# The opening of a two-block transformer kernel: modulation of the first norm in four 512-column pieces on TensorE, x loaded first, the tiles of the first two weight blocks taken by fours

## The chip, the cores and the metric

The kernel runs on one core of one Trainium2 chip. The core has TensorE (matrix products, called PE in the profile; its weight loads are PEld), VectorE (DVE), ScalarE (ACT), GpSimd (POOL) and SyncE (SP), the last of which issues most of the DMAs. The engines run side by side and meet only at semaphores. The metric is the device time of one execution in microseconds (us), lower is better. The kernel before takes 2187.24 us, the median of 3 runs (2186.17 to 2190.41).

## The reference

Two transformer blocks run one after the other on 512 tokens of width 1024. Only the start matters here:

```
mods = silu(c) @ w_ada + b_ada          # 9 groups of 1024: shift and scale of the first norm are groups 0 and 1
h    = x * rsqrt(mean(x*x) + eps) * g_ffn1 * (1 + mods[1]) + mods[0]
x    = x + gate * ffn(h)                # gate/up products, silu, product, down products
```

Later, block two needs a table of relative position biases: 8 heads, 640 distances each, spread over 128 partitions. Its rows are made in the opening and written to DRAM ("bias rows").

## The kernel before

**Layout.** Activations lie transposed, [128 partitions, 8 tiles of the width, 512 tokens]. Each fp32 weight and activation is split into a rounded part and a rest (`w_hi`/`w_lo`, `act_hi`/`act_lo`), and each product is three fast matmuls (hi·hi, hi·lo, lo·hi). All weights stream through two buffers `raw[0]`, `raw[1]` as 176 blocks of 1 MB (8 tiles x 256 columns). ScalarE makes `w_hi`, VectorE `w_lo`, and TensorE runs `block_fm`: 8 tiles x 2 halves x 3 = 48 matmuls a block. Nothing reorders instructions: each engine has one hand-written order, and a waiting instruction holds all behind it on its engine.

**The opening.** SP issues the bias table's small inputs (`rel`, half of `selector`), x (2 MB), six `ada_slot` and two `ada_raw` loads (w_ada groups 0 and 1, 1 MB each, with the identity among them), weight blocks 0 and 1, and after the bias rows are copied their 8 writes to DRAM. Loads of one queue land in the order of their issue. ScalarE squares x in two buffers in turn (`square`), GpSimd adds the squares up in `sumsq`, and between the squares ScalarE copies all 8 bias rows out of PSUM (`bias_rows`). VectorE forms the modulation: for each of 16 row tiles of w_ada one pass over 1024 columns into `ada_acc` (`ada_first_block`: 2 `tensor_scalar`, 14 `scalar_tensor_tensor`). TensorE then sums `ada_acc` over the partitions with 8 one-column matmuls a group (`ada_columns`), after which VectorE has `mods` and `gains` for all 8 tiles and starts the normed tiles (`prenorm`). The w_hi/w_lo of block 0 are made in halves (`first_low`), those of block 1 in quarters on ScalarE and GpSimd (`second_hi`, L1802). TensorE waits for `act_ready` tile by tile in the loop of the first ffn. `keep_warm` is filler: 128-column matmuls on ones and zeros. Groups 2 to 8 of the modulation are formed on VectorE during the ffn (`ada_block`), which the change leaves alone but for the place of the first blocks.

A plain fp32 matmul (the bias rows, all one-column sums, the filler) shows as two MATMUL records, a fast one as one.

Of the kernel before, what the change touches and what calls it, by code (L numbers as in the profile page):

```python
# [23 lines left out]
P = 128  # L24
# [26 lines left out]
ADA_FIRST = 8  # L51
WARM = 3
START = 2
XPRE_NORM = 6
# [61 lines left out]
def build(nc, ten):  # L116
    ctx = ExitStack()
    with ctx:
# [21 lines left out]
        with ExitStack() as s:  # L140
            ada_slots = [alloc(s, f"ada_slot{b}", [P, 2, D]) for b in range(4)]
        with ExitStack() as s:
            tail_gain, tail_sq = alloc(s, "tail_gain", [P, DT, S]), alloc(s, "tail_sq", [P, 4, S])
# [6 lines left out]
        with ExitStack() as s:  # L150
            ada_slots += [alloc(s, f"ada_slot{b}", [P, 2, D]) for b in (4, 5)]
# [30 lines left out]
        with ExitStack() as s:  # L182
            selector = alloc(s, "selector", [97, NDIST])
            rel = alloc(s, "rel", [97, 8])
            relb = alloc(s, "relb", [97, 8, P])
            biasrow = [alloc(s, f"biasrow{h}", [P, NDIST]) for h in range(8)]
        with ExitStack() as s:
            hid_hi, hid_lo = alloc(s, "hid_hi", [P, 8, S], F32R), alloc(s, "hid_lo", [P, 8, S], F32R)
            y = alloc(s, "y", [P, DT, S])
            with ExitStack() as t:  # L190
# [79 lines left out]
        ada_slots += ada_raw  # L270
        assert len(ada_slots) == ADA_FIRST
# [14 lines left out]
        ada_first_in = [sem(f"ada_first_in{b}") for b in range(ADA_FIRST)]  # L286
# [22 lines left out]
        first_hi, second_quarter = sem("first_hi"), sem("second_quarter")  # L309
        relb_ready, brow_sum, brow_copied = sem("relb_ready"), sem("brow_sum"), sem("brow_copied")  # L310
# [173 lines left out]
        def _(sp):  # L484
# [19 lines left out]
            def load_first(b):  # L504
                sp.dma_start(ada_slots[b][:].rearrange("p u n -> p (u n)"),
                             ten["ada"][b * BLOCK:(b + 1) * BLOCK].rearrange("(p n) -> p n", p=P)) \
                    .then_inc(ada_first_in[b], 16)


            for u in range(2):  # L510
                sp.dma_start(rel[64 * u:64 * u + 32, :], ten["rel"]).then_inc(rel_in, 16)
            sp.dma_start(selector[64:97, :], ten["selector"]).then_inc(sel_in, 16)
# [3 lines left out]
            sp.dma_start(ident, ten["consts"][:, 0:P]).then_inc(ident_in, 16)  # L516
            for b in range(2, ADA_FIRST):
                load_first(b)
# [5 lines left out]
            next_load(1, 0)  # L524
            next_ada(ADA_FIRST, 0)
            next_ada(ADA_FIRST + 1, 1)
            next_load(1, 1)
# [31 lines left out]
        def _(pe):  # L559
# [66 lines left out]
            def keep_warm(n):  # L626

                for _ in range(n):
                    mm(ps[:, 6, 0:P], ones[:], zeros[:, 0:P])
# [7 lines left out]
            def begin_stats(blocks=NT):  # L637
# [3 lines left out]
                pe.wait_ge(sumsq_step, 5 * (norms[0] + 1))  # L641
                add_columns(sumsq, blocks)

            def begin_stats_alone():
# [3 lines left out]
                for t in range(6):  # L648
                    pe.wait_ge(sq_ready, DT * nn + t + 1)
# [4 lines left out]
            def end_sums(blocks=NT):  # L654

                nn = norms[0]
                pe.wait_ge(sq_ready, DT * nn + DT - 1)
                add_columns(square[0], blocks)
                pe.wait_ge(sq_ready, DT * nn + DT)
# [17 lines left out]
            def begin_two_stats():  # L677

                mm(ps[:, 4, 0:2 * NT], zeros[:, 0:P], ones[:, 0:2 * NT], True, False)
                pe.wait_ge(sumsq_step, 5 * (norms[0] + 1))  # L680
# [5 lines left out]
            def two_stats():  # L686

                nn = norms[0]
                for e in range(2):
                    pe.wait_ge(sq_ready, DT * nn + DT - 1 + e)  # L690
# [12 lines left out]
            def begin_three_stats():  # L703

                mm(ps[:, 4, 0:3 * NT], zeros[:, 0:P], ones[:, 0:3 * NT], True, False)
                pe.wait_ge(sumsq_step, 5 * (norms[0] + 1))
# [7 lines left out]
            def three_stats():  # L714

                nn = norms[0]
                for e in range(2):
                    pe.wait_ge(sq_ready, DT * nn + DT - 1 + e)
# [35 lines left out]
            def ada_columns(g):  # L754

                pe.wait_ge(ada_step, DT * (g + 1))
                for j in range(DT):
                    last = mm(ps[:, 7, g * DT + j:g * DT + j + 1], ada_acc[g % 2][:, j * P:j * P + P],
                              ones[:, 0:1])
                last.then_inc(ada_sum, 1)  # L760
# [2267 lines left out]
```

## Time and profile before

| what | value |
|---|---|
| median of 3 runs | 2187.24 us |
| the profiled execution's own time | 2191.94 us |
| its span, first to last instruction | 2190.2 us |
| TensorE busy in the span | 2134.2 us, 97% |
| first matmul of weight block 0 | 42.01 us |
| silu of block 0 / of block 1 (each follows the block's last matmul) | 54.99 / 65.87 us |
| VectorE, ScalarE, GpSimd busy | 1165.1, 722.7, 43.1 us |

The rows below come from that one execution. "Busy" of TensorE counts overlapping records, so prices per matmul are taken from start to start over a run of equal ones. A row of the timeline gives the start, the duration of the merged run, the engine, line, operation, output<-inputs, form, count, and in brackets the idle time before and what ended it. PEclk is the clock granted to TensorE: 1.00 is 2.4 GHz and 0.50 is 1.2 GHz.

### The profile page before, as it was taken

How to read it: one execution, taken by the hardware profiler on the slowest of the kernel's cores; microseconds unless marked ns; L12 is line 12 of the kernel's file. 1: busy time of each engine (PE TensorE's matmuls, PEld its weight loads, DVE VectorE, ACT ScalarE, POOL GpSimd, SP SyncE). 2: the span in 40 equal slices, each digit the busy share in tenths (PEclk: the TensorE clock that was granted, in tenths of full speed). 3: DMA queues.
4: the chain of work that ended last, by engine and by line, in shares of the span. 5: the costliest groups of instructions: out<-in, count | busy, mean ns of one | idle time of the engine just before them, and what ended most of it. 6: DMA issues, size and time to landing. Idle time of an engine off the chain costs nothing.

```text
span 2190.2 us, 27763 instructions
## 1 busy us (share of the span) xinstructions
PE 2134.2 (97%) x10910; PEld 1755.5 (80%) x10910; DVE 1165.1 (53%) x1890; ACT 722.7 (33%) x1087; POOL 43.1 (2%) x30
## 2 busy tenths in 40 slices
PE   7999999999999999999999999998999999999998
PEld 6888888788887778788888887776688887888887
DVE  7666765644326765533333477775565455333335
ACT  4222212322323662331221344555443432212123
POOL 2000000000000000000000000000030000000000
PEclk9999999999999999999999999998999989999999
DMA  9655453222222112222222223310133122222222
GB/s 361 226 198 186 164 216 107 96 96 96 96 96 77 40 59 81 92 91 101 96 96 96 96 97 116 116 40 20 41 114 135 39 79 76 96 96 96 96 96 77
DMA packets 36447, 235.09 MB, mean 107 GB/s; under 512 B 4422, under 2 KB 6726, under 8 KB 8840
## 3 DMA queue, kind: packets, MB, share of 16 engines
q1 hardware_dynamic: 34988, 230.53, 29.5%
q10 hardware_dynamic: 1372, 3.37, 0.4%
q8 instruction: 59, 0.97, 0.2%
q14 instruction: 28, 0.23, 0.0%
HBM read 229.16 MB, written 4.72 MB: 107 GB/s over the span
## 4 chain that ended last, share of the span: by engine, by line
PE 91%; DVE 5%; ACT 2%; issue 1%; POOL 1%; DMA 0%; SPq 0%; DVEq 0%; ACTq 0%; POOLq 0%
PE ps L563 89%; PE ps L930 2%; ACT w_hi L1307 1%; DVE ada_acc L2043 1%; DVE w_lo L1862 1%; POOL x L1815 0%; DMA ada_slot<-in_ada 0%; DVE act_lo L1919 0%; DVE normed L1931 0%; ACT square L1307 0%; ACT pt L1307 0%; ACT L1307 0%; POOL sumsq L1811 0%; ACT act_hi L1307 0%; DVE act L1931 0%
## 5 line engine op out<-in xcount | busy, mean ns | idle before, releaser
L563 PE MATMUL ps<-act_hi,w_hi 128*128 128x512 f32 x1816 | 719.7, 396 | 10.0 <-DVE w_lo L1862 4.7
L563 PE MATMUL ps<-act_lo,w_hi 128*128 128x512 f32 x1816 | 710.1, 391 | 0.0
L563 PE MATMUL ps<-act_hi,w_lo 128*128 128x512 f32 x1816 | 709.7, 391 | 0.0
L1307 ACT ACTIVATE w_hi<-raw 128x2048 fp32r<-128x2048 f32 (+4 forms) x205 | 340.2, 1661 | 308.5 <-PE ps L563 299.6
L563 PEld LDWEIGHTS ps<-act_hi,w_hi 128*128 128x128 f32 x1816 | 342.6, 189 | 91.8 <-issue 11.7
L1862 DVE TENSOR_TENSOR w_lo<-raw,w_hi 128x2048 fp32r<-128x2048 f32 x163 | 373.5, 2292 | 69.3 <-ACT w_hi L1307 67.3
L563 PEld LDWEIGHTS ps<-act_hi,w_lo 128*128 128x128 f32 x1816 | 342.6, 189 | 72.3
L563 PEld LDWEIGHTS ps<-act_lo,w_hi 128*128 128x128 f32 x1816 | 342.8, 189 | 69.7 <-issue 1.0
L563 PE MATMUL ps<-hid_hi,w_hi 128*128 128x512 f32 (+1 forms) x680 | 260.4, 383 | 1.7 <-DVE hid_lo L2266 1.7
L563 PE MATMUL ps<-hid_lo,w_hi 128*128 128x512 f32 (+1 forms) x680 | 259.5, 382 | 0.0
L563 PE MATMUL ps<-hid_hi,w_lo 128*128 128x512 f32 (+1 forms) x680 | 259.5, 382 | 0.0
L2164 DVE TENSOR_TENSOR prod<-silu,ps 128x512 f32<-128x512 f32 x66 | 45.4, 687 | 352.3 <-ACT silu L1307 352.3
L1307 ACT ACTIVATE silu<-ps 128x512 f32<-128x512 f32 x66 | 39.5, 598 | 532.9 <-PE ps L563 532.9
L563 PEld LDWEIGHTS ps<-hid_hi,w_hi 128*128 128x128 f32 x680 | 127.7, 188 | 26.9 <-issue 1.9
L563 PEld LDWEIGHTS ps<-hid_hi,w_lo 128*128 128x128 f32 x680 | 127.7, 188 | 24.6
L563 PEld LDWEIGHTS ps<-hid_lo,w_hi 128*128 128x128 f32 x680 | 127.8, 188 | 24.5
L1307 ACT ACTIVATE pt<-ps 128x512 f32<-128x512 f32 (+5 forms) x84 | 48.2, 574 | 95.0 <-PE ps L930 95.0
L1980 DVE SCALAR_TENSOR_TENSOR x<-ps,gains,x 128x512 f32 (+1 forms) x44 | 31.0, 746 | 89.1 <-PE ps L563 89.0
L2028 DVE SCALAR_TENSOR_TENSOR ada_acc<-ada_raw,c_act,ada_acc 128x1024 f32<-128x1024 f32 x56 | 71.8, 1282 | 3.8 <-DVE ada_acc L2028 2.6
L2173 DVE TENSOR_TENSOR hid_lo<-prod,hid_hi 128x512 f32 (+1 forms) x66 | 45.7, 693 | 7.4
L1307 ACT ACT_TABLE_LOAD x37 | 47.5, 1283 | 2.5 <-issue 1.9
L1815 POOL TENSOR_TENSOR x<-x,normed 128x512 f32<-128x512 f32 x8 | 16.3, 2059 | 1575.0 <-DVE normed L1940 1575.0
(368 smaller groups left out, 2084.4 us busy)
## 6 DMA issues: line engine op xcount, KB each, us to landing
raw<-in_weights SPq DMA_DIRECT2D x176, 1024.0 KB, 4.9
ada_raw<-in_ada SPq DMA_DIRECT2D x30, 1024.0 KB, 4.9
ada_slot<-in_ada SPq DMA_DIRECT2D x6, 1024.0 KB, 14.5
bias_rows<-biasrow SPq DMA_DIRECT2D x8, 320.0 KB, 17.1
x<-in_x SPq DMA_DIRECT2D x1, 2048.0 KB, 8.2
table<-bias_rows ACTq DMA_DIRECT2D x1, 2048.0 KB, 8.8
result<-x SPq DMA_DIRECT2D x7, 256.0 KB, 2.1
consts<-in_consts SPq DMA_DIRECT2D x1, 1088.5 KB, 7.2
```

The source lines that it names most:

```text
L563: return nc.tensor.matmul(out, lhsT, rhs, start=start, stop=stop)
L930: last = nc.tensor.transpose(turned_to(g, w, k + P)[:, a, k:], sc(g)[:, a, k:k + w], ident)
L1307: return nc.scalar.activation(out, in_, func, **kw)
L1815: nc.gpsimd.tensor_tensor(x[:, t, :], x[:, t, :], normed[t % 2], ALU.add).then_inc(x_ready, 1)
L1862: v.tensor_tensor(w_lo[k][:], raw[k][:], w_hi[k][:].bitcast(F32), ALU.subtract).then_inc(split_lo, 1)
L1980: last = v.scalar_tensor_tensor(out=tile, in0=ps[:, 2 * k + u, :], scalar=gate[:, at], in1=tile, op0=ALU.mult, op1=ALU.add)
L2028: v.scalar_tensor_tensor(out=ada_acc[g % 2][:], in0=slot[:, u, :], scalar=c_act[:, at], in1=ada_acc[g % 2][:], op0=ALU.mult, op1=ALU.add). ...
L2043: ins = v.scalar_tensor_tensor(out=acc[:], in0=ada_slots[b][:, u, :], scalar=c_act[:, t:t + 1], in1=acc[:], op0=ALU.mult, op1=ALU.add)
L2164: v.tensor_tensor(prod[k][:], silu[k][:], ps[:, 2 * k + 1, :], ALU.mult).then_inc(block_used, 1)
L2173: v.tensor_tensor(lo_tile, prod[k][:], hi_tile.bitcast(F32), ALU.subtract).then_inc(hid_ready, 1)
```

## The change

SP issues x first, then the modulation as four pieces (`ADA_PIECES`): scale and shift of tiles 0 to 3 first, then of tiles 4 to 7. A piece is 8 row tiles x 512 columns (2 MB, two DMAs with runs of 2 KB). Weight blocks 0 and 1 are issued between pieces 1 and 2. Piece 3 shares piece 0's buffer and waits until TensorE has read it. The small inputs (`rel`, both halves of `selector`, `cols`, identity) are issued by ScalarE. The second load behind the bias rows' writes is now weight block 3.

TensorE forms the modulation. `ada_piece_rows`: 8 plain fp32 matmuls with `c_act` spread to 32 columns as weights, four of them side by side in the array's four column groups, two rounds accumulated. ScalarE copies the [128, 512] result (`rows_out`). `ada_piece_columns`: 4 one-column matmuls turn it into columns of bank 7. VectorE adds `b_ada` and the gain for four tiles at once (`quad_modulation`).

The squares of x have a buffer each (`open_sq`): ScalarE makes tiles 0 to 4, VectorE 5 to 7 and their sum, GpSimd adds tiles 0 and 1. TensorE sums over the partitions in five groups of 4 matmuls with 256-column filler (`dense`) between them; before, there were three groups. The squares now come after the bias copies, of which ScalarE and VectorE make four each.

VectorE makes the normed tiles 0 to 3, then `w_lo` halves of both blocks, then tiles 4 to 7. TensorE (`early_tile`) takes tiles 0 to 3 of block 0, piece 2, two tiles of block 1, piece 3, the other two, and then tiles 4 to 7 of both blocks. GpSimd makes no `w_lo` here any more. The sixteen VectorE passes over 1024 columns are gone.

```diff
+ADA_PIECES = ((1, 0), (0, 0), (1, 1), (0, 1))
+ROW_BANKS = (6, 4)
...
+            sp.dma_start(x[:], ten["x"]).then_inc(x_in, 16)
             load_first(0)
             load_first(1)
             load(0, 0)
             load(0, 1)
-            sp.wait_ge(brow_copied, 8)
+            load_first(2)
+            load_first(3)
+            sp.wait_ge(even_copied, 4)
+            sp.wait_ge(odd_copied, 4)
...
+            def ada_piece_rows(i):
+                pe.wait_ge(ada_first_in[i], 32)
+                if i >= 2:
+                    pe.wait_ge(rows_copied, i - 1)
+                for r in range(2):
+                    for c in range(4):
+                        t = 4 * r + c
+                        last = mm(ps[32 * c:32 * c + 32, ROW_BANKS[i % 2], :],
+                                  c_act[:, t:t + 1].to_broadcast([P, 32]), ada_slots[i][:, t, :],
+                                  r == 0, r == 1)
...
+            dense(WARM + 2, 7)
             pe.wait_ge(sel_in, 32)
             pe.wait_ge(relb_ready, 1)
...
+            for t in (2, 3, 4):
+                pe.wait_ge(open_act, t + 1)
+                add_columns(open_sq[:, t, :])
+                dense(1, 3)
+            pe.wait_ge(open_pool, 1)
+            add_columns(open_sq[:, 0, :])
+            dense(1, 3)
+            pe.wait_ge(open_dve, 1)
+            add_columns(open_sq[:, 5, :], stop=True).then_inc(ms_ready, 1)
+            ada_piece_rows(0)
+            keep_warm(2, bank=3)
...
+            ada_piece_columns(0)
+            dense(2, 3)
+            ada_piece_rows(1)
+            dense(1, 3)
+            ada_piece_columns(1)
+            dense(5, 3)
...
+            for t in range(4):
+                early_tile(0, t)
+            ada_piece_rows(2)
+            early_tile(1, 0)
+            early_tile(1, 1)
+            ada_piece_rows(3)
+            ada_piece_columns(2)
+            early_tile(1, 2)
+            ada_piece_columns(3)
+            early_tile(1, 3)
+            for k in range(2):
+                for t in range(4, DT):
+                    early_tile(k, t)
```

TensorE between the last bias row and the first weight block, before (consts is the identity, rinv the reciprocal root, zeros<-ones the filler):

```order
L563 MATMUL ps<-ones,zeros 128x4
L563 MATMUL ps<-ones,sumsq 128x1 x4
L563 MATMUL ps<-ones,square 128x1 x8
L563 MATMUL ps<-ones,ada_acc 128x1 x8
L563 MATMUL ps<-consts,rinv 128x128 x4
L563 MATMUL ps<-zeros,ones 128x128 x12
L563 MATMUL ps<-ones,ada_acc 128x1 x8
L563 MATMUL ps<-zeros,ones 128x128 x15
```

and in the changed kernel, from the fourth group of sums on:

```order
L574 MATMUL ps<-ones,open_sq 128x1 x4
L574 MATMUL ps<-zeros,ones 128x256
L574 MATMUL ps<-ones,open_sq 128x1 x4
L574 MATMUL ps<-ada_slot,c_act 32x512 x8
L574 MATMUL ps<-zeros,ones 128x128 x2
L574 MATMUL ps<-consts,rinv 128x128 x4
L574 MATMUL ps<-quarter_sum,ada_rows 128x1 x4
L574 MATMUL ps<-zeros,ones 128x256 x2
L574 MATMUL ps<-ada_slot,c_act 32x512 x8
L574 MATMUL ps<-zeros,ones 128x256
L574 MATMUL ps<-quarter_sum,ada_rows 128x1 x4
L574 MATMUL ps<-zeros,ones 128x256 x5
```

The spread of rinv (consts,rinv) now stands between the rows and the columns of piece 0, and the first weight block behind two pieces.

VectorE from the start of the squares to the first rest of an activation, in the changed kernel (before, 16 passes over `ada_acc` stand ahead of `mods`):

```order
L2413 COPY biasrow<-ps 128x640 x4
L2418 TENSOR_TENSOR open_sq<-x 128x512 x3
L2420 TENSOR_TENSOR open_sq<-open_sq 128x512
L2421 TENSOR_TENSOR open_sq<-open_sq 128x512
L2424 TENSOR_TENSOR ada_part<-consts 128x32
...
L2120 TENSOR_TENSOR mods<-ps,cols 128x2x4
L2124 SCALAR_TENSOR_TENSOR gains<-mods,cols 128x4
L2131 SCALAR_TENSOR_TENSOR normed<-x,gains,ps 128x512
L2113 TENSOR_TENSOR w_lo<-raw,w_hi 128x1024
L2131 SCALAR_TENSOR_TENSOR normed<-x,gains,ps 128x512
L2139 SCALAR_TENSOR_TENSOR act_lo<-normed,mods,act_hi 128x512
```

Between the second normed tile and the modulation no pass over w_ada is left; one half of `w_lo` stands ahead of the first `act_lo`.

## Rows read from the trace of the kernel before

**Rows 1.** The chain that ended last, cut to the first 110 us: start, duration.
```profile
by line: PE ps L563 63.6%; DVE ada_acc L2043 14.9%; DMA ada_slot<-in_ada 9.3%; DVE act_lo L1919 3.2%; DVE normed L1931 1.8%; DVE ada_acc L2039 1.3%; issue 1.0%; DVE w_lo L2052 1.0%; SPq L511 0.7%; ACT act_hi L1307 0.7%; DVE act L1931 0.6%; 
...
2.52 10.22 DMA ada_slot<-in_ada
...
49.16 60.88 PE ps L563 x267
```

**Rows 2.** Timeline of TensorE, 0 to 75 us.
```profile
6.34 4.64 PE L563 MATMUL ps<-selector,relb 33*128 33x512 f32 x16 [3.98 <-DVE relb L2316]
13.23 4.64 PE L563 MATMUL ps<-selector,relb 33*128 33x512 f32 x16 [2.26 <-ACT biasrow L1307]
...
21.38 1.86 PE L563 MATMUL ps<-ones,sumsq 128*128 128x1 f32 x8 [1.52 <-POOL sumsq L1796]
23.11 3.55 PE L563 MATMUL ps<-ones,square 128*128 128x1 f32 x16
...
36.96 1.84 PE L563 MATMUL ps<-ones,ada_acc 128*128 128x1 f32 x16
38.66 3.60 PE L563 MATMUL ps<-zeros,ones 128*128 128x128 f32 x30
42.01 0.47 PE L563 MATMUL ps<-act_hi,w_hi 128*128 128x512 f32 x1
```

**Rows 3.** Timeline of ScalarE, 0 to 75 us.
```profile
17.92 1.30 ACT L1307 ACTIVATE biasrow<-ps 128x640 f32<-128x640 f32 x2 [0.32 <-PE ps L563]
...
26.70 0.26 ACT L1307 ACTIVATE root<-ps,eps 128x4 f32<-128x4 f32 x1 [4.71 <-PE ps L563]
32.53 2.00 ACT L1307 ACTIVATE w_hi<-raw 128x1024 fp32r<-128x1024 f32 x2 [5.57 <-DMA raw<-in_weights]
...
65.87 0.60 ACT L1307 ACTIVATE silu<-ps 128x512 f32<-128x512 f32 x1 [8.48 <-PE ps L563]
```

**Rows 4.** Timeline of VectorE, 0 to 75 us.
```profile
3.83 2.36 DVE L2316 TENSOR_SCALAR relb<-ones,rel 33x128 f32<-33x128 f32 x8
...
36.47 1.22 DVE L2052 TENSOR_TENSOR w_lo<-raw,w_hi 128x1024 fp32r<-128x1024 f32 x1
...
41.71 0.74 DVE L1931 SCALAR_TENSOR_TENSOR normed<-x,gains,ps 128x512 f32<-128x512 f32 x1
```

**Rows 5.** Groups of matmuls by form in 19:27, 1796:1804, 1619:1622.6, 899:902.4, 131:131.3 us: busy, mean ns.
```profile
L563 PE MATMUL ps<-ones,square 128*128 128x1 f32 x16 | 3.6, 352 | 0.0
...
L563 PE MATMUL ps<-ones,xprod 128*128 128x1 f32 x16 | 3.7, 352 | 0.0
...
L563 PE MATMUL ps<-ones,square 128*128 128x1 f32 x15 | 1.8, 250 | 0.0
...
L563 PE MATMUL ps<-ones,square 128*128 128x1 f32 x10 | 1.3, 244 | 0.7 <-ACT square L1307 0.7
L563 PE MATMUL ps<-act_hi,w_hi 128*128 128x512 f32 x2 | 0.9, 432 | 0.0
...
L563 PE MATMUL ps<-ada_part,quarter_sum 128*32 128x8 f32 x8 | 0.2, 186 | 0.0
```

**Rows 6.** Windows: busy us by engine, then PEclk, DMA share, GB/s.
```profile
1619.23:1622.64 3.41, 2.78 (x25) 2.70 (x26) 2.24 (x3) 1.71 (x2) 0.00 (x0) 1.00 0.29 38
1622.64:1626.06 3.42, 3.42 (x19) 3.42 (x18) 2.15 (x3) 0.99 (x2) 2.52 (x3) 0.50 0.67 273
899.02:902.43 3.41, 2.69 (x19) 2.36 (x18) 0.75 (x1) 0.63 (x1) 0.00 (x0) 1.00 0.22 94
902.43:905.85 3.42, 2.69 (x22) 2.41 (x21) 0.97 (x3) 0.27 (x2) 0.00 (x0) 1.00 0.00 0
1793.31:1810.38 17.07, 16.50 (x72) 15.84 (x73) 5.89 (x14) 3.04 (x5) 4.92 (x4) 0.50 0.27 100
```

**Rows 7.** DMA issues of the page: KB each, us to landing.
```profile
table<-bias_rows ACTq DMA_DIRECT2D x1, 2048.0 KB, 8.8
x<-in_x SPq DMA_DIRECT2D x1, 2048.0 KB, 8.2
```

More of the change, by code:

```diff
@@ L285, in build @@
         ident_in = sem("ident_in")
[L286 removed]
+        ada_first_in = [sem(f"ada_first_in{b}") for b in range(len(ADA_PIECES))]
         sel_in, rel_in, mem_in = sem("sel_in"), sem("rel_in"), sem("mem_in")
@@ L504, in load_first @@
             def load_first(b):
[L505 to L512, printed above, removed]
+                if b == 3:
+                    sp.wait_ge(ada_step, 4)
+                g, j = ADA_PIECES[b]
+                group = ten["ada"][4 * g * BLOCK:(4 * g + 4) * BLOCK]
+                group = group.rearrange("(b p u n) -> p b u n", b=4, p=P, u=2)
+                for u in range(2):
+                    sp.dma_start(ada_slots[b][:, u:DT:2, :],
+                                 group[:, :, u, S * j:S * j + S]).then_inc(ada_first_in[b], 16)
             sp.dma_start(x[:], ten["x"]).then_inc(x_in, 16)
@@ L835, in ffn @@
                     for first, end in gu_loops(n, ada):
+                        if ada and third == 0 and first == 0:
+                            first = 1
                         if paired and third == 0:
@@ L999, in _, with dense @@
                 mm(ps[:, 6, k:k + 1], ones[:], ones[:, 0:1]).then_inc(block_done, 1)
+            def dense(n, bank):
+                for _ in range(n):
+                    mm(ps[:, bank, 0:256], ones[:], zeros[:])
+            dense(WARM + 2, 7)
             pe.wait_ge(sel_in, 32)
@@ L1551, in second_hi @@
-            def second_hi(t):
-                if t == 0:
-                    act.wait_ge(raw_in[1], 16)
-                if t < 4:
-                    pair = slice(2 * t, 2 * t + 2)
-                    fn(w_hi[1][:, pair, :], raw[1][:, pair, :]).then_inc(split_hi if t == 3 else second_quarter, 1)
-            act.wait_ge(mods_ready, 1)
-            prenorm(mods[:, 0:8], after=second_hi)
+            for t in range(5):
+                fn(open_sq[:, t, :], x[:, t, :], ACT.Square).then_inc(open_act, 1)
@@ L1560, in _ @@
+            rows_out(0)
+            rows_out(1)
+            half_hi(0, 0)
+            act.wait_ge(quad_mods, 1)
+            prenorm(mods[:, 0:8], first=0, end=2)
+            half_hi(1, 0)
+            prenorm(mods[:, 0:8], first=2, end=4)
+            half_hi(0, 1)
+            half_hi(1, 1)
+            rows_out(2)
+            rows_out(3)
+            act.wait_ge(quad_mods, 2)
+            prenorm(mods[:, 0:8], first=4, end=DT)
             ffn(AT["ffn1"], x, second_split=True)
```

284 lines of the change are left out of this document (160 added, 124 removed).

## The prediction

> **What bounds the kernel now.** I read the page first: TensorE is busy 97% of the span, so only what holds it up is worth anything. The chain of waits for the first 110 us [rows 1] says where that is: up to 31.37 the end hangs on the load of w_ada and the VectorE passes over it (L2043 holds 14.9% of that stretch), then on a few TensorE and VectorE steps, and from 49.16 on TensorE alone: 267 matmuls in 60.88 us, 0.228 us each. So the opening is serial time, and what comes after block 1 only shifts with it. I therefore cost the change by two dates: the start of the first weight block, 42.01 before [rows 2], and the end of block 1, told by its silu at 65.87 [rows 3]. Between them lie 96 matmuls x 0.228 = 21.9 us of work in 23.9 us: 2.0 us of waiting for tiles.
>
> **The clock of the opening.** The windows give PEclk 1.00 from the start, but the durations don't: a one-column record takes 352 ns in the opening's sums, exactly what it takes in a stretch granted 0.50 (1793 to 1810) [rows 5, 6], and 250 ns in one granted 1.00. So the sums of before ran at 1.2 GHz. By 36.96 they run at 2.4 GHz: 16 one-column records in 1.70 us to the next row, where 8 took 1.73 us at 21.38 [rows 2]. Prices, low / full clock: a group of 4 one-column matmuls (8 records) 1.73 / 0.85 us; filler of 128 columns 0.45 / 0.22 (15 in the 3.35 us before 42.01), of 256 columns 0.85 / 0.43; a plain fp32 matmul of 512 columns 1.7 / 0.85, from the bias rows: two pairs of (512+128) columns take 4.64 us less some 0.4 of tail, 2.1 us a pair, with two heads side by side in the two halves of the array.
>
> **Part 1, up to the bias rows.** Before, they start at 6.34, when VectorE has made relb (2.36 us, from 3.83) [rows 2, 4]. Now `rel` and `selector` go out on ScalarE's queue while x goes on SP's. x takes 8.2 us to land [rows 7], so from 0.75 to about 9. How two queues share is not shown; the bounds are no delay (the bias rows then start at 6.5, behind the new filler: 5 x 0.85 from about 2.2) and all small loads behind x (rel at 8.5, start at 11). I take 8.5, about the middle. In the Trainium skill, "DMA: Bandwidth & Descriptors" (Issuing engines are not separate DMA queues) says that DMAs of different issuers run on the same 16 engines and interleave, and that issuing on several saves only the issue time. No row here settles it; it speaks for a start later than 6.3.
>
> **Part 2, bias rows.** Four pairs in a row, 4 x 2.1 = 8.5 us at the low clock; the stop of 2.26 us before the third pair [rows 2] goes, as ScalarE and VectorE copy one row each (0.65 [rows 3], about 0.8 on VectorE). Such an unbroken stretch may bring the full clock in its course, as the 12 fillers did before; I take 1.5 us off: they end at 15.5, the last copy at 16.5. Loads are no bound here: x is there at 9, piece 0 (2 MB, and 2 KB runs cost little, as the bias table's 2 MB in 8.8 us beside x's 8.2 shows [rows 7]) at about 14.5, piece 1 at 19.5, block 0's weights at 22.
>
> **Part 3, the sums.** Before, the squares lay between the copies and hid behind them. Now they come after: the first three cost ScalarE 3 x 0.56 = 1.7 us (start to start), so the first group can't start before about 18.3. Then 5 groups of one-column sums and 4 fillers: 5 x 1.73 + 4 x 0.85 = 12.1 us low, 5 x 0.85 + 4 x 0.43 = 6.0 full. The question of the case is which. TensorE has just stood 2.5 us for the squares, and two thirds of what follows are one-column products. The nearest stretch is 1619.23 to 1622.64: 25 records, 15 of them of one column and the other 10 of 128, and the stretch behind it is granted 0.50 [rows 5, 6]. Against it stands 899.02 to 902.43, 19 records with one-column ones and 512-column ones (three pairs of them), which kept 1.00. Filler of one 256-column matmul to four of one column is nearer to the first. I take the full clock for the first two groups and the low one for the rest: 12.1 - 2.6 = 9.5, so the mean square is done at 27.8. Before, the root started at 26.70 [rows 3]: two groups more eat what the bias rows gave. Bounds: 22 (all full; VectorE's three squares and two sums, 5 x 0.74, then end late) and 31.
>
> **Part 4, to the first tile.** The root (0.26) hides behind piece 0. Then in a row: piece 0 at the low clock 2 x 1.7 + 0.2 = 3.6 if four column groups run side by side; 2 fillers 0.9; spread of rinv, now at the full clock as after any stretch of wide products, 0.9; columns 0.85; filler 0.85; piece 1 1.9; filler 0.4 and 0.5 more for ScalarE's copy (0.6 plus two hand-overs); columns 0.85; VectorE's mods and gains 0.6, normed 0.74, w_lo half 1.22, normed 0.74, act_lo 0.7 [rows 4] and a hand-over: 4.1. Sum 14.9, first tile at 42.7, against 42.01. The 31.37 to 42.01 of before held much of the same, and the VectorE passes that went were worth no more than this.
>
> **Part 5, the stream.** 21.9 us of matmuls, plus what was not there: pieces 2 and 3, 2 x 1.9, and their columns, 2 x 0.85, all on TensorE between tiles: 5.5 us. Waits: tiles 4 to 7 need `quad_mods` 2, which comes at the end of the columns of piece 3; behind it VectorE needs 0.5 + 0.74 + 0.74 and ScalarE 0.7 (they overlap in part: 2.7 with hand-overs), while TensorE has one tile, 6 x 0.228 = 1.4, to cover it: 1.3 idle, and 0.4 at other hand-overs. GpSimd no longer slows VectorE, so the tiles' 0.74 + 0.7 = 1.44 on VectorE nearly match 1.37 on TensorE. Stream 21.9 + 5.5 + 1.7 = 29.1 against 23.9. Block 1 ends at 42.7 + 29.1 = 71.8, against 65.87: +5.9. I take 0.4 off for a bias phase that gains more from the clock: **+5.5 us**. Block 2's w_lo (ScalarE 1.9, VectorE 2.3, from block 0's silu) ends less than 1 us before it is needed, a cover of its own that I cost at nothing and at up to 1 if it is gone. The lead of the later loads stays.
>
> Against the median: 2187.24 + 5.5 = **2192.7 us**. The profiled execution took 2191.94, 4.7 above the median, which I put to clock stretches later in the span; so the change is set on the median, and on that execution it would be 2197.4. A measurement of this kernel can tell about 0.2%, 4.4 us, from no change.
>
> **The rivals.**
> *The full clock is held through the sums* (22%). The mean square is done at 22, piece 0 costs 1.9, the two fillers behind it 0.45: part 4 is 12.7, first tile at 34.7, end at 63.8, -2.1: 2185.1 us. With the small loads not delayed either, all about 3.7 earlier: -5.8, 2181.4 us. This is the one that ends faster; it decides where the first tile starts: before 36.8 (65.9 - 29.1) the change gains, before 32.4 by more than 0.2%. For it: the filler is there, and TensorE never stands once the sums run. In the Trainium skill, "TensorE: Matmul & The Clock Gate" (Why this matters for your kernels) tells to keep TensorE continuously busy and without long idle gaps for the full clock. By that rule this rival would be the likeliest. The trace doesn't bear it out for one-column work: TensorE was busy 16.50 of 17.07 us at a granted 0.50 [rows 6].
> *In between* (17%): the clock falls late or comes back early, first tile at 36 to 41: -0.5 to +4, middle 2189 us.
> *The column groups don't run side by side* (6%): each piece costs 8 x 0.85 = 6.8 instead of 1.7, four times 5.1: +20 more, 2213 us. The only rows are 8 records of 8 columns within 0.2 us where one takes 186 ns [rows 5], which run together but move little. In the Trainium skill, "TensorEngine Tiling (Array Packing)" (Theoretical Speedup) gives up to 4 times for a small side of 32; that is what the sum assumes.
> The likeliest case has 55%: 2189.5 to 2197.
>
> **How the numbers follow.** Faster by over 0.2%: 9 of the 22 and 4 of the 17 = 13%. Within 0.2%: 10 of the 55, 13 of the 22, 10 of the 17 = 33%. Slower: 45, 3 and 6 = 54%. The range leaves out the 6, the best 6 of the first rival and a few on top: 2183 to 2198.
>
> **What would show it.** Right: one-column records of 352 ns in the sums of open_sq; the root near 28; first tile at 41 to 44; the two pieces within the stream at some 1.9 us each; the silu of block 1 near 71.5. Wrong: 250 ns in all the sums and a first tile before 37; bias rows that start at 6.5 or after 10; a piece of 6 us; or a gain or loss behind 75 us, where I put none.

## The result, and the profile after

| | before | after |
|---|---|---|
| median, six runs each | 2186.70 us (2183.22 to 2191.80) | 2200.55 us (2194.69 to 2207.32) |
| the profiled execution, its span | 2191.94, 2190.2 us | 2194.69, 2192.9 us |
| bias rows begin | 6.34 us | 11.66 us |
| root of the first norm | 26.70 us | 35.06 us |
| first tile of block 0 | 42.01 us | 50.52 us |
| silu of block 0 / of block 1 | 54.99 / 65.87 us | 74.87 / 80.31 us |

The changed kernel is slower: the ratio is 1.0055, with a 95% interval of 1.0037 to 1.0073, or 12 us. The prediction said slower by 5.5 us, at 2192.7, and at most 2198: its direction held, its size and its range did not.

The chain that ended last, cut to the first 110 us of the kernel after (start, duration), where [rows 1] had the load of w_ada and VectorE's passes:

```profile
1.21 7.62 DMA rel<-in_rel
...
9.15 0.28 DVE relb L2403
```

The passes are gone. In their place stands a load of 1 KB that takes 7.62 us, and from 11.66 on little but TensorE. Its timeline, 0 to 112 us, against [rows 2]:

```profile
2.21 4.61 PE L574 MATMUL ps<-zeros,ones 128*128 128x256 f32 x10
11.66 8.90 PE L574 MATMUL ps<-selector,relb 33*128 33x512 f32 x32 [4.83 <-DVE relb L2403]
...
22.91 1.86 PE L574 MATMUL ps<-ones,open_sq 128*128 128x1 f32 x8 [0.78 <-ACT open_sq L1385]
24.64 1.20 PE L574 MATMUL ps<-zeros,ones 128*128 128x256 f32 x2
25.64 1.71 PE L574 MATMUL ps<-ones,open_sq 128*128 128x1 f32 x8
...
34.95 3.64 PE L574 MATMUL ps<-ada_slot,c_act 128*32 128x512 f32 x16
38.52 1.22 PE L574 MATMUL ps<-zeros,ones 128*128 128x128 f32 x4
39.53 1.72 PE L574 MATMUL ps<-consts,rinv 128*128 128x128 f32 x8
...
42.95 1.92 PE L574 MATMUL ps<-ada_slot,c_act 128*32 128x512 f32 x16
...
50.52 0.47 PE L574 MATMUL ps<-act_hi,w_hi 128*128 128x512 f32 x1 [1.59 <-DVE act_lo L2139]
...
56.17 1.92 PE L574 MATMUL ps<-ada_slot,c_act 128*32 128x512 f32 x16
...
60.99 1.92 PE L574 MATMUL ps<-ada_slot,c_act 128*32 128x512 f32 x16
62.85 1.05 PE L574 MATMUL ps<-quarter_sum,ada_rows 128*128 128x1 f32 x8
...
69.11 0.47 PE L574 MATMUL ps<-act_hi,w_hi 128*128 128x512 f32 x1 [1.44 <-DVE act_lo L2139]
```

Read it by durations. The five groups of sums start 2.6 us apart from 22.91 on, what a group at 1.73 and a filler at 0.85 cost at the low clock: all five are slow. Piece 0 takes 3.64 us, the three later ones 1.92. The windows of the same execution (busy us of PE, PEld, DVE, ACT and POOL, then PEclk, DMA share, GB/s) say when the clock came back:

```profile
6.80:10.21 3.41, 0.03 (x1) 0.00 (x0) 1.14 (x6) 0.00 (x0) 0.00 (x0) 1.00 0.98 338
10.21:20.50 10.29, 8.84 (x32) 4.75 (x32) 3.79 (x10) 2.32 (x4) 0.00 (x0) 0.50 1.06 412
20.50:40.93 20.43, 18.64 (x79) 14.81 (x78) 5.93 (x11) 5.64 (x10) 1.46 (x1) 0.50 0.50 192
40.93:50.00 9.07, 7.89 (x51) 5.06 (x50) 3.16 (x6) 2.51 (x4) 0.00 (x0) 1.00 1.01 355
```

The record of the clock in the trace, from which PEclk is worked out, begins with a rise at 6.80. So the ten fillers themselves ran at the low clock (4.61 us), and the rise came as the last of them ended. TensorE then stood idle for the small load and the clock fell, at 10.21, before the bias rows began; it stayed at 1.2 GHz for 30.7 us, though TensorE was busy in 27.5 of them. ScalarE's timeline against [rows 3]:

```profile
35.06 0.26 ACT L1385 ACTIVATE root<-ps,eps 128x4 f32<-128x4 f32 x1 [9.64 <-PE ps L574]
...
74.87 0.60 ACT L1385 ACTIVATE silu<-ps 128x512 f32<-128x512 f32 x1 [1.87 <-PE ps L574]
...
80.31 0.60 ACT L1385 ACTIVATE silu<-ps 128x512 f32<-128x512 f32 x1 [3.03 <-PE ps L574]
```

**Where the 14.4 us of the opening went in the span.** Block 1's silu is 14.44 us late, but the span is only 2.7 longer. The same silu of a late block (ScalarE's timeline of the kernel after, then of the kernel before) is 2.49 late:

```profile
2135.07 0.60 ACT L1385 ACTIVATE silu<-ps 128x512 f32<-128x512 f32 x1 [8.48 <-PE ps L574]
```
```profile
2132.58 0.60 ACT L1307 ACTIVATE silu<-ps 128x512 f32<-128x512 f32 x1 [8.48 <-PE ps L563]
```

The rest lies in stretches granted 0.50 between 400 and 1820 us: by the clock records the kernel before has 64.7 us of them in its execution, the kernel after 20.4 (for example 17.07 us at 1793.31 [rows 6], where the kernel after has a granted 0.80). They differ from execution to execution, and the medians are 13.9 apart. Work between such stretches takes the same time to 0.01 us in both, so in what follows I judge an edit by the date of block 1's silu in its profile, and beside it by the medians.

### The profile page after: what moved, and what is told of

Its sections match the earlier page's. It is cut to its first block, busy times and chain, and to the rows that moved or that the text cites. A ratio compares the mean times of both kernels' runs of the same rounds, so it can differ in the third digit from the quotient of the medians.

```text
span 2192.9 us, 27870 instructions
## 1 busy us (share of the span) xinstructions
PE 2132.0 (97%) x10974; PEld 1747.8 (80%) x10974; DVE 1153.5 (53%) x1887; ACT 721.3 (33%) x1082; POOL 29.2 (1%) x22
## 4 chain that ended last, share of the span: by engine, by line
PE 91%; DVE 4%; ACT 3%; issue 1%; POOL 1%; DMA 0%; ACTq 0%; DVEq 0%; POOLq 0%
PE ps L574 89%; PE ps L957 2%; ACT w_hi L1385 1%; DVE w_lo L1936 1%; POOL x L1889 0%; DVE act_lo L1993 0%; DMA rel<-in_rel 0%; ACT square L1385 0%; DVE act L2005 0%; DVE normed L2005 0%; ACT pt L1385 0%; ACT L1385 0%; POOL sumsq L1885 0%; ACT act_hi L1385 0%; DVE mem L2804 0%
## 5 line engine op out<-in xcount | busy, mean ns | idle before, releaser
L1385 ACT ACTIVATE w_hi<-raw 128x2048 fp32r<-128x2048 f32 (+2 forms) x203 | 339.8, 1676 | 301.0 <-PE ps L574 297.0
L574 PE MATMUL ps<-w_hi,act_hi 128*128 128x256 f32 x128 | 39.0, 305 | 0.0
```

The source lines that it names most:

```text
L574: return nc.tensor.matmul(out, lhsT, rhs, start=start, stop=stop)
L1385: return nc.scalar.activation(out, in_, func, **kw)
```

## The experiments

My theory after the result: two independent losses. The small loads reach the chip late because x is beside them (5 us), and TensorE's clock, once down, stays down over bias rows, sums and piece 0 (the rest). Rivals: ScalarE's queue itself is slow; one-column products can't hold a clock; the pieces or the transfers are the bound.

| kernel | bias rows: start, us | first tile | silu of block 1, against before | median against before's | ratio, 95% interval |
|---|---|---|---|---|---|
| changed kernel | 11.66, 8.90 | 50.52 | 80.31, +14.44 | +13.9 | 1.0055 (1.0037 to 1.0073) |
| e1 small loads first | 6.31, 4.79 | 39.89 | 69.67, +3.80 | +4.7 | 1.0020 (1.0009 to 1.0030) |
| e2 filler up to the bias rows | 11.69, 4.79 | 45.26 | 75.04, +9.17 | +13.1 | 1.0055 (1.0038 to 1.0072) |
| e3 no filler in the sums | 11.30, 8.90 | 46.06 | 75.82, +9.95 | +8.9 | 1.0037 (1.0023 to 1.0052) |
| e4 wide sums | 11.06, 8.90 | 42.00 | 71.76, +5.89 | +4.8 | 1.0027 (1.0016 to 1.0037) |
| e5 e1 and e4 | 6.26, 4.79 | 33.11 | 62.88, -2.99 | -2.2 | 0.9984 (0.9966 to 1.0003) |
| e6 e1 and e3 | 6.77, 5.17 | 38.04 | 67.83, +1.96 | one run, 2185.07 | |
| e7 e1, bias rows twice | 6.77, 9.32 | 45.33 | 75.11, +9.24 | one run, 2198.37 | |
| e8 e5 and a bridge | 6.26, 4.79 | 30.24 | 60.02, -5.85 | -5.5 | 0.9980 (0.9964 to 0.9997) |
| e9 e8, piece 2 first | 6.77, 5.00 | 30.95 | 58.95, -6.92 | -7.4 | 0.9966 (0.9954 to 0.9979) |
| e10 x waits | 6.76, 8.91 | 45.37 | 75.15, +9.28 | one run, 2196.70 | |
| e11 e1 and a bridge | 6.52, 4.80 | 34.31 | 64.08, -1.79 | one run, 2189.95 | |
| e12 e2 and e3 | 11.42, 4.79 | 40.73 | 70.49, +4.62 | +7.8 | 1.0032 (1.0019 to 1.0045) |

The kernel before, run beside them, had medians of 2188.11 (e1 to e4), 2187.19 (e5 to e8), 2188.93 (e9 to e11) and 2187.21 us (e12). All dates are those of one profiled execution of each kernel; a single time says little (e6's is 2 us under the kernel before, its opening 2 us later).

### e1: the small loads ahead of x

The increments of semaphores are left out of this cut and the ones below. In e1 `cols` also moves to the head of ScalarE's queue.

```
 sync queue:
+for u in range(2):
+    sp.dma_start(rel[64 * u:64 * u + 32, :], ten["rel"])
+sp.dma_start(selector[64:97, :], ten["selector"])
 sp.dma_start(x[:], ten["x"])
 scalar queue:
-for u in range(2):
-    act.dma_start(rel[64 * u:64 * u + 32, :], ten["rel"])
-act.dma_start(selector[64:97, :], ten["selector"])
```

> Against the changed kernel only the small loads move: both rel loads and half of the selector go back to SyncE's queue ahead of x, as before the change. Theory A (the small loads beside x are the first loss, and what follows is bound by the chain from the bias rows on): rel lands near 3.6 us as before instead of 8.83, the bias rows start at 6.4 to 7.0 instead of 11.66, and first group of sums, mean square, first tile and second silu all come 4 to 5 us earlier (about 18.5, 30.5, 46, 76); the time falls by 4 to 5 us, to about 2196 where the changed kernel is 2200.5. Rival B (x or the first piece was the later input, and the head start is lost in a wait for them): x ends at 9 to 10 us and piece 0 at 14.4, so sums that start at 18 wait for neither; B gives a first tile still at 50 and no gain. Rival C (the clock): bias rows that begin while the clock is still high after the ten fillers (6.8 to 10.2 in the changed kernel) run their first pair at full clock, and the gain is 6 to 7 us.

TensorE's timeline of e1:

```profile
6.31 4.79 PE L577 MATMUL ps<-selector,relb 33*128 33x512 f32 x32 [0.31 <-DVE relb L2403]
...
13.45 1.87 PE L577 MATMUL ps<-ones,open_sq 128*128 128x1 f32 x8 [0.78 <-ACT open_sq L1388]
...
25.49 3.60 PE L577 MATMUL ps<-ada_slot,c_act 128*32 128x512 f32 x16
...
39.89 0.47 PE L577 MATMUL ps<-act_hi,w_hi 128*128 128x512 f32 x1 [1.59 <-DVE act_lo L2139]
```

Theory A named the loss, rival C the further gain by the clock, and both put it too small. The bias rows start 5.35 us earlier, and as they now follow the fillers at once they run wholly at the full clock, 4.79 us instead of 8.90: 9.5 us by the first group. The groups themselves are at the low clock again. So the place of three small loads is worth 10.6 us of the opening's 14.4; the time fell by some 8.

### e10: the queue or the company

```
+sp.wait_ge(rel_in, 32)
+sp.wait_ge(sel_in, 32)
 sp.dma_start(x[:], ten["x"])
```

> The changed kernel, its small loads still on ScalarE's queue, but SyncE waits until rel and selector have landed before it issues x. Theory A (they were late because their packets shared the DMA engines with x's, not because of the queue that issues them): rel lands at 3 to 4 us instead of 8.83, the bias rows start at 6.3 to 7 on the full clock, and x and the pieces land 2 to 3 us later than before (x at 12); the squares then wait for x by about 0.5 us, root at 26, first tile at 40 to 41, within 1.5 us of the run with the small loads first. Rival B (ScalarE's queue is slow to issue or fetch them): rel lands at 6 or later even without x beside it, and the opening is no better.

VectorE's and TensorE's timelines of e10:

```profile
2.88 0.07 DVE L2401 MEMSET rel<- 1x8 f32 x1 [1.58 <-DMA rel<-in_rel]
```
```profile
2.22 4.61 PE L576 MATMUL ps<-zeros,ones 128*128 128x256 f32 x10
6.76 8.91 PE L576 MATMUL ps<-selector,relb 33*128 33x512 f32 x32
```

Issued from ScalarE's queue with x held back, `rel` is there at 2.9 us instead of 8.8: the company of x delays it, not the queue. The rest of the expectation failed in an instructive way. The bias rows follow the fillers as in e1, 0.45 us later, but at 1.2 GHz: here 4.61 us of filler did not raise the clock, and the bias rows did not raise it in 8.91 us; the clock record begins with a rise at 35.49. In e7 the same fillers took the same 4.61 us, and the rise came at 7.62, so that all but the first 0.85 us of the bias rows ran at the full clock. Over the eleven profiles that begin with these ten fillers the first rise stands between 5.02 and 7.62 in eight, and at 28.15 or later in three (e3, e4, e10). So part of what e1 won is not certain in each execution.

### e2: TensorE at work until the loads are there

```
-dense(WARM + 2, 7)
+dense(16, 7)
```

> Against the changed kernel only the filler ahead of the bias rows grows, from 10 instructions to 32, so that TensorE is at work until the small loads are there (10 took 4.61 us at the low clock up to 6.8, 22 more at 0.21 to 0.24 at the full clock end near 11.7). The filler delays nothing by more than 0.3 us. Theory A (products with operands of 33 rows do not keep the clock): the bias rows start at the full clock and the granted clock falls while they run; at most the first pair or two are short, the end of the bias rows moves from 20.56 to 18 or 19, the sums are at the low clock as before, and the time falls by 1.5 to 2.5 us. Rival B (an unbroken run of work keeps a clock that is once high): the bias rows take 4.5 to 5 us instead of 8.9, their end is at 16.5, first group at 18.8, everything 4 us earlier. Rival C: the clock falls at once and nothing changes.

```profile
2.22 9.50 PE L574 MATMUL ps<-zeros,ones 128*128 128x256 f32 x32
11.69 4.79 PE L574 MATMUL ps<-selector,relb 33*128 33x512 f32 x32
...
18.83 1.87 PE L574 MATMUL ps<-ones,open_sq 128*128 128x1 f32 x8 [0.78 <-ACT open_sq L1385]
```

(The row names are those of TensorE's timeline.) Rival B holds for the bias rows: begun at the full clock they keep it. After them TensorE waits 1.01, then 0.78 us, and the sums are slow again. 5.3 us of opening gained, more than either theory put, but the median of four runs did not move. e12 takes this up.

### e7: what 33 rows can hold

```
-for first, end in ((0, S), (S, NDIST)):
+for first, end in 2 * ((0, S), (S, NDIST)):
```

> The small loads ahead of x, and every product of the bias rows issued twice (the same sums twice, the output is the same): 64 instructions in place of 32, begun at the full clock at 6.31. It asks whether products with operands of 33 rows hold the full clock, which they did not raise in 8.9 us of unbroken work in the changed kernel. Theory A (they do not count as work for the clock): the granted clock falls near 10 to 12.5 us while they run, so that some 4 to 6 us of them run at full clock and the rest at half; they take 13 to 15 us in all and end at 20 to 21. Rival B (they hold what they cannot raise): 9.6 us, ended at 15.9, with the clock high up to the end.

Groups of TensorE by form in e7, 6.5 to 16.2 us, and in the changed kernel, 11.6 to 20.6 (busy, mean ns):

```profile
L577 PE MATMUL ps<-selector,relb 33*128 33x512 f32 x32 | 8.7, 622 | 0.0
```
```profile
L574 PE MATMUL ps<-selector,relb 33*128 33x512 f32 x16 | 7.9, 1074 | 4.8 <-DVE relb L2403 4.8
```

64 instructions in 9.32 us: rival B. The clock record has the rise at 7.62, 0.85 us into them, and the next fall at 17.86, behind them. The same products run at 2.4 GHz for 8.5 us here and do not bring it back in 8.90 us in the changed kernel.

### e3 and e6: the filler between the sums

```
 add_columns(open_sq[:, t, :])
-dense(1, 3)
```

> Against the changed kernel the four fillers between the five groups of one-column sums are left out. Theory A (they were dead weight, as the clock stayed at its low level through all five groups in spite of them): each took 0.85 us, so mean square comes 3.4 us earlier (root at 31.7 instead of 35.06), first tile at 47.1, and the time falls by 3 to 3.5 us. Rival B (they are what lets the clock rise at 40.93): the clock then rises later, after piece 0 and into piece 1, and gives back 1 to 2.5 us; the time falls by 1 to 2 us or less.

> The small loads ahead of x, and the one-column sums kept but without the four fillers between them. Theory A (one-column products neither hold nor raise the clock, and the fillers were dead weight): the sums take 8.65 us at the low clock from 13.45 on, the granted clock stays low until piece 0 has run, root at 22.2, first tile 3.4 to 3.6 us earlier than with the small loads first alone (39.89), so 36.4. Rival B (with the sums so near the bias rows they start at the full clock): sums in 4.3 us, first tile at 32.

TensorE's timelines of e3 and e6:

```profile
22.56 8.69 PE L574 MATMUL ps<-ones,open_sq 128*128 128x1 f32 x40 [0.78 <-ACT open_sq L1383]
```
```profile
14.28 8.65 PE L577 MATMUL ps<-ones,open_sq 128*128 128x1 f32 x40 [0.98 <-ACT open_sq L1386]
22.86 3.64 PE L577 MATMUL ps<-ada_slot,c_act 128*32 128x512 f32 x16
```

Theory A in both: at the low clock the four fillers were 3.4 us of dead weight, and the clock stayed low through the sums without them as with them. The first tile came 4.46 us earlier in e3 (0.36 of it from an earlier start of the bias rows, 0.66 as the spread of the reciprocal root took 1.06 instead of 1.72). In e6 it came only 1.85 earlier than in e1, where 3.4 to 3.6 were expected: the bias rows began 0.46 later and were partly slow, and the clock came back one step later, behind the fillers that follow piece 0 (1.22 instead of 0.71).

### e4: wide sums

```
-add_columns(open_sq[:, t, :])
-dense(1, 3)
+mm(ps[:, 4, :], ones[:], open_sq[:, t, :], t == 2, False)
 ...
-fn(root[:, 0:NT], ps[:, 4, 0:NT], ACT.Sqrt, ...)
+fn(open_sq[:, 1, :], ps[:, 4, :], ACT.Sqrt, ...)
-v.reciprocal(rinv[:, 0:NT], root[:, 0:NT])
+v.reciprocal(ps[:, 5, :], open_sq[:, 1, :])
-for i in range(NT):   # on TensorE
-    last = mm(ps[:, 5, i * P:i * P + P], rinv[:, i:i + 1].to_broadcast([P, P]), ident)
```

> Against the changed kernel the sums of squares are one product each of 512 moving columns with a matrix of ones (the sum then stands in all 128 rows at once), instead of four products with one moving column each; the four fillers and the spread of the reciprocal root (1.72 us) fall away, and the root and the reciprocal run over 512 columns. Theory A (one-column products do not count as work for the clock, 512-column ones do): a group costs 1.73 us at the low clock as before, but the clock rises during the sums or piece 0, by 30 us instead of 40.93; mean square is ready by 30.5 to 31.6, piece 0 takes 1.9 instead of 3.64, first tile comes at 41 to 43, 7 to 9 us earlier, and the time falls by 6 to 9 us, to about the kernel before or just above. Rival B (the clock does not rise earlier than before relative to piece 0): only the fillers (3.4) and the spread (1.7) go, first tile at 45.5, the time falls by 5. Rival C (the reciprocal over 512 columns becomes the bound): 16 columns took 0.25 us and 4 took 0.18, which gives 3.3 us for 512; root at 31.6 and reciprocal to 36, which lies beside pieces 0 and 1, so it should not decide; if it costs 8 us, first tile stays at 47 or later.

```profile
22.40 7.38 PE L574 MATMUL ps<-open_sq,ones 128*128 128x512 f32 x10 [2.44 <-ACT open_sq L1379]
29.72 1.92 PE L574 MATMUL ps<-ada_slot,c_act 128*32 128x512 f32 x16
...
42.00 0.47 PE L574 MATMUL ps<-act_hi,w_hi 128*128 128x512 f32 x1 [1.62 <-DVE act_lo L2134]
```

Theory A. These rows of TensorE's timeline show the clock back in the last two sums: 7.38 us instead of 8.65, piece 0 at 1.92, and no fillers or spread. The clock record has the rise at 28.15, against 40.93 in the changed kernel. First tile 8.5 us earlier, time 7.6 lower. Of these 8.5, 3.4 are the fillers, 1.6 the spread, 0.6 an earlier start of the bias rows, and some 3 the clock.

### e5, e8 and e11: the gap between bias rows and sums

e5 is e1 and e4 together. e8 adds, and e11 adds to e1 alone:

```
-pe.wait_ge(even_copied, 4)
-pe.wait_ge(odd_copied, 4)
+pe.wait_ge(even_copied, 3)
+pe.wait_ge(odd_copied, 3)
+dense(5, 3)
+pe.wait_ge(even_copied, 4)
+pe.wait_ge(odd_copied, 4)
```

> Both edits at once: the small loads ahead of x, and the sums of squares as products of 512 moving columns without fillers and spread. The bias rows should end at 11.1 as with the small loads first alone. Theory A (the two gains add, since one lies ahead of the sums and the other in them): the granted clock falls near 12.4 as there, sums start at 13.4 and last 7.4 to 8.7, first tile 12.3 after their end as in the wide-sums run, so at 33 to 34.5; second silu at 63 to 64.5, which is 1.4 to 2.9 earlier than the kernel before had it (65.87), and the time is 0 to 3 us under the kernel before: 2185 to 2188 where it is 2188.1. Rival B (the wide products begin so soon after the bias rows that the clock stays at its upper level): sums end at 18 and first tile is at 30 to 31; time 5 to 6 us under. Rival C (the transfers become the bound: pieces landed at 14.4 and 20.7 and the first weight block later): first tile not before 36, no gain over the kernel before.

> Small loads ahead of x and wide sums, and five fillers of 256 columns (0.43 us each at full clock, 2.1 us) between the bias rows and the sums, where TensorE waits 2.3 us for the copies and the first square. Theory A (the gap between bias rows and sums is what lets the clock fall): it stays at the upper level through sums and piece 0; sums end at 17.5 to 18.5, first tile at 30 to 32, second silu at 60 to 62, 4 to 6 us earlier than in the kernel before; time 2182 to 2184. Rival B (the clock falls whatever is in the gap, because of the 33-row products ahead of it): the sums run at the low clock and the result is that of the kernel without the bridge, or the fillers delay the first sum by up to 2 us. Rival C: the transfers set the first tile (first weight block and its halves not before 33).

> Small loads ahead of x, five fillers in the gap between bias rows and sums, and the sums as the change has them (one moving column, a filler of 256 columns after each group). The clock is then high when the sums begin, as the prediction assumed for its first two groups. Theory A (one-column products do not hold the clock, and the fillers between them are too little): the granted clock falls within two to three groups, so that sums take 9 to 11 us, root at 23 to 25. Rival B (groups and fillers hold a clock that is high, as the 33-row products did): five groups at 0.85 and four fillers at 0.43, 6 us, root at 19.8, and first tile 5.5 us earlier than with the small loads first alone (39.89).

TensorE's timelines of e5, e8 and e11:

```profile
13.50 7.40 PE L577 MATMUL ps<-open_sq,ones 128*128 128x512 f32 x10 [2.44 <-ACT open_sq L1382]
```
```profile
10.98 2.43 PE L577 MATMUL ps<-zeros,ones 128*128 128x256 f32 x10
13.50 4.53 PE L577 MATMUL ps<-open_sq,ones 128*128 128x512 f32 x10
...
30.24 0.47 PE L577 MATMUL ps<-act_hi,w_hi 128*128 128x512 f32 x1 [1.62 <-DVE act_lo L2137]
```
```profile
16.42 0.95 PE L577 MATMUL ps<-ones,open_sq 128*128 128x1 f32 x8
17.23 0.68 PE L577 MATMUL ps<-zeros,ones 128*128 128x256 f32 x2
17.75 0.95 PE L577 MATMUL ps<-ones,open_sq 128*128 128x1 f32 x8
...
19.98 3.53 PE L577 MATMUL ps<-ada_slot,c_act 128*32 128x512 f32 x16
```

A window of e11, and ScalarE's row of block 1's silu in e8:

```profile
17.00:20.40 3.40, 3.40 (x28) 3.06 (x31) 0.29 (x3) 0.26 (x1) 0.00 (x0) 0.92 1.07 421
```
```profile
60.02 0.60 ACT L1385 ACTIVATE silu<-ps 128x512 f32<-128x512 f32 x1 [3.04 <-PE ps L577]
```

e5, theory A: the gains nearly add (17.4 us of opening, 10.6 and 8.6 alone), and the kernel is level with the one before. e8, theory A: the gap of 2.44 us was what let the clock fall (at 12.45 in e5). With filler in it, which delays nothing (the first sum starts at 13.50 in both), the sums take 4.53 us instead of 7.40 and the clock stays up until 404.56; in e9, with the same bridge, until 403.15. This kernel beats the one before, by 0.2%. The transfers, the third rival, were not the bound down to a first tile of 30.24.

e11 is the test of the prediction's own doubt. One-column groups with filler between them, entered at the full clock, run at it over all five groups (6.3 us from 13.67 to 19.98), rival B. But the clock record has a fall at 19.86, at the end of the fifth group, though TensorE had not stood since 2.22, and piece 0 pays for it (3.53 us instead of 1.92). With the wide sums in the same place (e8) it did not fall. So theory A was right that such groups lose the clock and wrong on how soon.

### e9: the third piece ahead of the first tile

```
 sync:    load(0, 0)
+         load_first(2)
          load(0, 1)
-         load_first(2)
 tensor:  ada_piece_columns(1)
-         dense(5, 3)
+         ada_piece_rows(2)
          for t in range(4): early_tile(0, t)
-         ada_piece_rows(2)
```

> The bridged kernel (small loads ahead of x, wide sums, five fillers ahead of them; first tile 30.24, second silu 60.02), and in it the third piece's products ahead of the first tile, in place of the five fillers there (2.40 us), with the third piece's load ahead of the second weight block's. Theory A (a piece between the tiles costs its whole 1.92 us, since TensorE is the bound in the stream, while ahead of the first tile it takes the place of filler and of a wait of 1.62): first tile still at 30.2 if the piece has landed by 28.3, second silu at 58.1, and the time falls by 1.9 against the bridged kernel, to 2179 to 2181 where the kernel before has 2187 to 2188. Rival B (the load decides: the piece lands after 28.3, or the second weight block's later landing delays its first half, which ScalarE took at 30.09): the first tile comes 1 to 3 us later and the gain is gone. Rival C: the opening gains 1.9 and clock dips later in the program, which differ from kernel to kernel, give back more than that.

TensorE's timeline of e9, and VectorE's and ScalarE's:

```profile
28.98 1.92 PE L577 MATMUL ps<-ada_slot,c_act 128*32 128x512 f32 x16 [1.91 <-DMA ada_slot<-in_ada]
30.95 0.47 PE L577 MATMUL ps<-act_hi,w_hi 128*128 128x512 f32 x1
```
```profile
30.06 0.74 DVE L2136 SCALAR_TENSOR_TENSOR act_lo<-normed,mods,act_hi 128x512 fp32r<-128x512 f32 x1
```
```profile
58.95 0.60 ACT L1384 ACTIVATE silu<-ps 128x512 f32<-128x512 f32 x1 [3.03 <-PE ps L577]
```

The piece landed at 29.0, not 28.3, but in this execution that cost nothing. The first tile came 0.71 us after e8's, and by just that the sums had begun late (14.21 against 13.50), as the bias rows began 0.5 late and were partly slow. VectorE's first `act_lo` ended at 30.80, 0.15 before the first tile, as in e8 (30.09 and 30.24). From first tile to block 1's silu it is 28.00 us instead of 29.78: a piece between the tiles costs 1.8 of its 1.9 us. That is theory A for the stream, and net 1.1 us in the opening. Had the sums begun as early as in e8 and the piece landed no sooner, it would have held the first tile up by the same 0.7 us; no run shows that. This kernel has the lowest ratio: 2181.52 us median of seven runs beside 2188.93, 0.9966. The intervals of e8 and e9 overlap, so that e9 is faster than e8 is not shown by the times.

### e12: does the time follow the opening?

e12 has the edits of e2 and e3 together.

> The changed kernel with TensorE kept at work up to the bias rows (32 fillers of 256 columns instead of 10) and without the four fillers between the one-column sums. Alone, the first edit took 5.3 us from the opening and nothing from the time (2201.24 against 2200.5), the second 4.5 from the opening and 3.5 from the time. In the opening the two should add: bias rows from 11.7 at the full clock in 4.8 us, sums from 18.8 at the low clock in 8.7, root at 27.6, first tile at 41.9 (3.3 to 3.5 under the 45.26 of the first edit alone), second silu at 71.6, 5.7 later than in the kernel before. Theory A (the time follows the opening, and the first edit's missing gain was chance: four runs with other dips of the clock later in the program): the median is 5 to 7 us above the kernel before. Rival B (9.5 us of filler at the start cost 4 us somewhere later, through the clock): the median is 9 to 11 us above.

TensorE's timeline of e12:

```profile
18.56 7.84 PE L574 MATMUL ps<-ones,open_sq 128*128 128x1 f32 x40 [0.98 <-ACT open_sq L1383]
```

The opening gained more than expected (+4.62, as the clock held into the first sums: 7.84 us), but the median is 7.8 above the kernel before; by the ratio 7.0, interval 4.2 to 9.8. That lies between the two theories. Over the other kernels with several runs, median and opening differ by at most 1.1 us (the changed kernel -0.6, e1 +0.9, e3 -1.1, e4 -1.1, e5 +0.8, e8 +0.4, e9 -0.5); over the two with the long filler (e2, e12) by +4.0 and +3.2. That long filler costs some 3 us somewhere later is not shown. Both intervals still hold the opening's own date (9.17 us is a ratio of 1.0042, 4.62 one of 1.0021), and the profile of e12 speaks against it: between 400 and 1820 us it has 64.7 us granted 0.50, as the kernel before, and its span is 4.6 us longer, just what the opening lost. The question stays open.

## Why the prediction was wrong in size

By its own steps, with the error that each added to the date of block 1's silu (71.4 predicted, 80.31 measured):

- **Part 1** put the start of the bias rows at 8.5, as the middle of 6.5 and 11. It was 11.66: +3.2. The step that failed is the choice of the middle. The case "all small loads behind x" was nearly right, as e1 and e10 show: `rel` landed at 8.83, when x (0.75 and 9.0 us) was all but there, and the 11 was even 0.7 low. The sentence of the Trainium skill named there, "DMA: Bandwidth & Descriptors" (Issuing engines are not separate DMA queues), says that DMAs of different issuers interleave on the same engines; the trace agrees in that a queue of their own did not spare the small loads the company of x. How late they would be it does not say.
- **Part 2** priced the pairs well (8.5 against 8.90) but took off 1.5 for a clock rising in them: +1.9. It failed because it took any unbroken work for work that raises the clock; 8.90 us of 33-row products did not (nor in e3, e4, e10). In e1 and e2, which entered them at the full clock, they ran at it to the end, and in e7 from the rise 0.85 us into them.
- **From there to the first group** 2.8 was put, 2.35 measured: -0.45.
- **Part 3** had the prices right: 12.1 at the low clock, and 12.04 was measured (22.91 to 34.95). The choice of full clock for the first two groups was wrong: +2.5. What failed is its premise that the sums would be entered at the full clock: it was low since 10.21, and groups entered low stay low (e3, e10). On its own question, how long one-column products hold a clock, it was half right: e11, entered at the full clock, lost it with TensorE never idle, but after five groups and not two.
- **Part 4** gave 14.9, measured 15.6: +0.7, the spread still at the low clock (1.57 us to the next row instead of 0.9). The column groups ran side by side as assumed: 3.64 and 1.92 for a piece, predicted 3.6 and 1.9, so that rival fell.
- **Part 5** gave 29.1, measured 29.8: +0.7. The two pieces cost 1.92 each, the wait ahead of tile 4 was 1.44 (1.3 predicted). e9 confirms that this work is in the path. The 0.4 taken off at the end for more gain from the clock was a further +0.4.

Together +8.9 (3.2 from the loads, 5.1 from the clock), which answers to the 8.4 by which the medians' +13.9 exceeds +5.5. The rival with the full clock held through the sums put the end at 63.8, -2.1, and e11 has 64.08, -1.79. That they meet is luck in part: in e11 the sums ended at 19.98 and not at 22, and piece 0 cost 3.5 us and not 1.9. What this rival needed was not in the change: small loads in time and a bridge over the gap. Its further 3.7 us for loads that are not delayed has no working behind it; the prediction's own dates for the bias rows, 8.5 and 6.5, give 2.0. The Trainium skill's rule that it leaned on, "TensorE: Matmul & The Clock Gate" (Why this matters for your kernels), to keep TensorE busy without long gaps, bore out in e8, where closing one gap of 2.44 us gave 2.9 us; in the changed kernel it does not suffice, as 27.5 busy us of 30.7 left the clock low.

The range left out too much above. Both bounds that it named in parts 1 and 3 were passed at their bad end at once (11 and 31 became 11.66 and 34.95). They are not independent: a late start is also an idle stretch, in which the clock fell here (10.21), and e2, which fills that stretch, has the bias rows in 4.79 us instead of 8.90.

## What to carry to other kernels

Price a small load by what is issued beside it: the kilobytes at the head of a serial chain go ahead of the megabytes, and a queue of their own does not do it. Where a chain of short TensorE steps follows an idle stretch, ask at which clock it is entered, close the gaps with filler that nothing waits for, and leave filler out where the clock is low anyway. Between two forms of a sum that cost the same, try the wide one: here the clock was back 12.8 us earlier with it (e4), it kept the clock where the narrow one lost it (e8 and e11), and it spared the spread behind.

## What the runs showed of the hardware that was not expected

- The same work ran on at a high clock and did not bring back a low one. 33-row products ran at 2.4 GHz for 8.5 us (e7) and stayed at 1.2 GHz for 8.9 us (the changed kernel, e3, e4, e10). One-column groups with 256-column filler ran at 2.4 GHz for 6.2 us before it fell (e11), and stayed at 1.2 GHz for 12.0 (the changed kernel). In sums of 128 rows and 512 columns, entered at 1.2 GHz, it rose within 7.4 us (e4, e5).
- The same start of the program can go either way: ten fillers over 4.61 us were followed by bias rows at the full clock in e7 (but for the first 0.85 us) and at the low one in e10. The Trainium skill, "TensorE: Matmul & The Clock Gate" (What's actually happening), says that the number of slow matmuls at a kernel's start differs from run to run; the two traces agree.
- Of two loads of 1 KB, issued beside a load of 2 MB, the second took until 8.83 us to land, 7.62 after issue. VectorE could begin on them at 8.95; at 2.88 with the big load held back (e10), at 3.55 with it behind them on one queue (e9).
- Until the first change in the clock record, PEclk reads 1.00 whatever the clock is: in e10 it reads 1.00 over bias rows of 8.91 us, which take 4.79 at the full clock. Go by durations there:

```profile
6.76:15.70 8.94, 8.91 (x33) 4.51 (x32) 2.47 (x3) 2.11 (x3) 0.00 (x0) 1.00 0.97 394
```
